# Two token tiles read the first feed-forward's weights in one pass, and the first tile's attention is moved to a stretch of its own

### What does this kernel compute?

```python
x = x + 0.5 * rms_norm(swiglu(rms_norm(x, ln_ffn1_pre), w_ffn1_in, w_ffn1_out), ln_ffn1_post)
xn = rms_norm(x, ln_mix_pre)
q_swa, k_swa, v_swa, q_mem, x_rnn, g_rnn = split(xn @ w_in)
o_swa = sink_softmax(q_swa k_swa^T, window of 128, 8 heads on 2 kv heads) @ v_swa
o_mem = softmax(q_mem mk^T, 256 memory rows, 4 heads) @ mv
h     = rg_lru(causal_conv(x_rnn))
x = x + rms_norm(concat([o_swa, o_mem, h * gelu(g_rnn)]) @ w_out, ln_mix_post)
x = x + 0.5 * rms_norm(swiglu(rms_norm(x, ln_ffn2_pre), w_ffn2_in, w_ffn2_out), ln_ffn2_post)
# swiglu(x) = (silu(gate) * up) @ w_out, with gate, up = split(x @ w_in)
```

### What does the change do?

Tile 1's input slots of feed-forward 1 are put among tile 0's, four slots of one and four of the other in turn, on the same ring slabs; the slabs are let go after tile 1, and the separate load of these weights from scratch for tile 1 is left out. The order becomes: input slots of both tiles, output slots of tile 0, `MEM`, output slots of tile 1, `MP` of tile 0, a new stretch `AP` of 12 points with tile 0's attention and recurrence, `MO` of tile 0, and on as before. Tile 1's gated products lie in mixer buffers that are unused until then (`gT_1`). In `AP` the scores go over three pairs of PSUM banks and two buffers of P. Tile 1's rows are loaded at the start; the conversions of the second feed-forward's weights, the gain vectors and the first norms are issued at other points.

```diff
+    gT_1 = [mixT[:, c, :] for c in range(8)]
+    for t in (rg_u[:], rg_r[:], rg_i[:], rg_a[:], rg_g[:, 0, :], rg_g[:, 1, :], hbuf[:]):
+        gT_1 += [t.bitcast(BF16)[:, h * NT:(h + 1) * NT] for h in range(2)]
...
+    P_1 = gflat[:, 0:1024].rearrange("p (h k) -> p h k", h=4)
...
-    POINTS = f_points(0, 0) + [("MEM", 0, 0, 0)] + [("MP", 0, 0, g) for g in range(16)]
+    POINTS = [("F", 0, ti, t) for k in range(0, NFC, 4) for ti in range(2) for t in range(k, min(k + 4, NFC))]
+    POINTS += f_points(0, 0)[NFC:] + [("MEM", 0, 0, 0)] + f_points(0, 1)[NFC:]
+    POINTS += [("MP", 0, 0, g) for g in range(16)] + [("AP", 0, 0, k) for k in range(12)]
     for ti in range(NTILES):
-        if ti < NTILES - 1:
+        if 0 < ti < NTILES - 1:
             POINTS += f_points(0, ti + 1)
...
-    for ti in range(2):
-        weave(f_points(0, ti + 1), ti, *DENSE)
+    ALONE = (list(range(12)), (3, 2, 1, 0), ((1, 2, 3, 4, 5, 6, 7, 8), (7, 8, 9, 10, 11, 12, 13, 14)))
+    weave([("MP", 0, 0, g) for g in (10, 12, 14)] + [("AP", 0, 0, k) for k in range(12)], 0, *ALONE)
+    weave(f_points(0, 2), 1, *DENSE)
...
+    for s in range(4):
+        k = ("F", 0, 0, s // 2 * 2)
+        norm(k, k, ("F", 0, 0, 2 + s // 2), "f1", 1, s)
...
-        return ti > 0 if fi == 0 else 0 < ti < NTILES - 1
+        return ti > 1 if fi == 0 else 0 < ti < NTILES - 1
+
+    GPOST_AT = [("F", 0, 0, 8), ("F", 0, 1, 24), ("AP", 0, 0, 6)]
...
     SEQ += [(0, p) for p in f_pieces(0)] + [(0, ("w", 0, h, 0)) for h in range(2)] + [(0, ("m", 0, c, 0)) for c in range(6)]
     for ti in range(NTILES):
-        if ti < NTILES - 1:
+        if 0 < ti < NTILES - 1:
             SEQ += [(ti + 1, p) for p in f_pieces(0)]
...
+    def use(fi, ti):
+        return 0 if fi == 0 and ti == 1 else ti
+
+    def g_at(fi, ti, fc):
+        return gT_1[fc] if (fi, ti) == (0, 1) else gT[:, fc, :]
...
+    def score_bank(ti, u):
+        return [0, 2, 4][u % 3] if ti == 0 and u > 2 else 4
+
+    def P_of(ti, u):
+        return P_1 if ti == 0 and u % 2 else P[:]
...
-            if fc % 2:
+            if fc % 2 and (fi, ti) != (0, 0):
                 for h in range(2):
...
-                        done_with(ti, ("i", fi, fc // 2, h), up_mm, key)
+                        done_with(use(fi, ti), ("i", fi, fc // 2, h), up_mm, key)
...
-                at = ("F", 0, 0, 24 + j) if j < EARLY else ("F", 0, 1, (j - EARLY) * 17 // 10)
+                at = ("F", 0, 0, 22 + j) if j < 8 else ("F", 0, 1, 14 + j) if j < 16 else ("AP", 0, 0, 2 * (j - 16))
...
-        for n in TOUCH[:4]:
+        for n in TOUCH[:8]:
...
-        for s in range(4):
-            load_x(0, s)
+        for ti in range(2):
+            for s in range(4):
+                load_x(ti, s)
```

More of the change, by code:

```diff
@@ L23 @@
 RING = 15
-EARLY = 6
 class Sig:
@@ L143, in emit @@
     hlast = sb("hlast", [128, 2])
[L144 to L147, removed]
+    rg_u, rg_r, rg_i, rg_a = [sb("rg_" + k, [128, NT]) for k in "uria"]
     rg_ub = sb("rg_ub", [128, NT], BF16)
@@ L187, in emit @@
     gates_in = sig("gates_in")
-    gpost_in = sig("gpost_in")
+    gpost_in = [sig("gpost_in%d" % i) for i in range(3)]
     rgc_act = sig("rgc_act")
@@ L284, in emit @@
     for ti in range(NTILES):
-        after = ("MO", 0, ti - 1, 0) if ti else ("MEM", 0, 0, 0)
+        after = ("MEM", 0, 0, 0) if ti == 0 else ("MP", 0, 0, 0) if ti == 1 else ("MO", 0, ti - 1, 0)
         for s in range(3):
@@ L292, in emit @@
         if ti == 0:
-            norm(after, after, ("MP", 0, 0, 0), "mx", 0, 3)
+            norm(after, after, ("F", 0, 1, 22), "mx", 0, 3)
             AT[after].append(("post", "f1", S, 0))
-            norm(after, after, ("MP", 0, 0, 0), "mx", S, 0)
-            for s in range(4):
-                k = [0, 4, 7, 10][s]
-                norm(("MP", 0, 0, k), ("MP", 0, 0, k + 1), ("MP", 0, 0, [4, 7, 10, 14][s]), "f1", 1, s)
+            norm(after, after, ("F", 0, 1, 22), "mx", S, 0)
+        elif ti == 1:
+            norm(("MP", 0, 0, 1), ("MP", 0, 0, 2), ("MP", 0, 0, 4), "mx", 1, 3)
         else:
@@ L331, in tanh_gate @@
     def tanh_gate(fi, ti):
-        return ti > 0 if fi == 0 else 0 < ti < NTILES - 1
-    XBUF = {("f1", 0): 0, ("mx", 0): 1, ("mem", 0): 0, ("f1", 1): 0}
-    b = 1
+        return ti > 1 if fi == 0 else 0 < ti < NTILES - 1
+    GPOST_AT = [("F", 0, 0, 8), ("F", 0, 1, 24), ("AP", 0, 0, 6)]
+    XBUF = {("f1", 0): 0, ("f1", 1): 1, ("mx", 0): 1, ("mem", 0): 0}
+    b = 0
     for ti in range(NTILES):
@@ L468, in x_of @@
         kind, ti, s = key
-        if kind == "mem" or (kind == "f1" and 0 < ti < S):
+        if kind == "mem" or (kind == "f1" and 1 < ti < S):
             return xs[:]
@@ L481, in unit, with P_last @@
         return ("swa", u // 3, u % 3) if u % 3 < 2 else ("mem", u // 3, 0)
+    def score_bank(ti, u):
+        return [0, 2, 4][u % 3] if ti == 0 and u > 2 else 4
+    def P_of(ti, u):
+        return P_1 if ti == 0 and u % 2 else P[:]
+    def P_last(ti, u):
+        if ti == 0:
+            return (0, u - 2) if u > 1 else None
+        return (ti, u - 1) if u else (ti - 1, 11 if ti > 1 else 10)
     def unit_chunks(u):
@@ L544, in qk @@
             kind, s, j = unit(u)
-            for b in (4, 5):
+            sb_ = score_bank(ti, u)
+            for b in (sb_, sb_ + 1):
                 banks.claim(pe, b, (exp_done, (ti, u, 3)))
@@ L557, in qk @@
                 for kv in range(2):
-                    pe.matmul(ps[:, 4 + kv, 0:512 - m0], lhsT=ident[:], rhs=mask[:].rearrange("p a b c -> p (a b c)")[:, m0:512], start=True, stop=False)
+                    pe.matmul(ps[:, sb_ + kv, 0:512 - m0], lhsT=ident[:], rhs=mask[:].rearrange("p a b c -> p (a b c)")[:, m0:512], start=True, stop=False)
                 for cl in range(2):
@@ L561, in qk @@
                         pr = slice(kv * 64, (kv + 1) * 64)
-                        m = pe.matmul(ps[:, 4 + kv, cl * 256:cl * 256 + s * 128 + 256 - k0], lhsT=mixT[pr, 2 * j + cl, tc], rhs=kT[pr, k0:s * 128 + 256],
+                        m = pe.matmul(ps[:, sb_ + kv, cl * 256:cl * 256 + s * 128 + 256 - k0], lhsT=mixT[pr, 2 * j + cl, tc], rhs=kT[pr, k0:s * 128 + 256],
                                       start=False, stop=cl == 1)
@@ L570, in qk @@
                         pr = slice(pm * 64, (pm + 1) * 64)
-                        m = pe.matmul(ps[:, 4 + pm, cm * 256:(cm + 1) * 256], lhsT=mixT[pr, 4 + cm, tc], rhs=mkT[pr, cm, :], start=True, stop=True)
+                        m = pe.matmul(ps[:, sb_ + pm, cm * 256:(cm + 1) * 256], lhsT=mixT[pr, 4 + cm, tc], rhs=mkT[pr, cm, :], start=True, stop=True)
             qk_mm.then_inc(m, (ti, u))
@@ L578, in p_transposes @@
                 for h in range(4):
-                    m = pe.transpose(out=psb[:, (blk * 4 + h) * 128:(blk * 4 + h + 1) * 128], in_=P[:, h, blk * 128:(blk + 1) * 128], identity=ident[:])
+                    m = pe.transpose(out=psb[:, (blk * 4 + h) * 128:(blk * 4 + h + 1) * 128], in_=P_of(ti, u)[:, h, blk * 128:(blk + 1) * 128], identity=ident[:])
             pt_mm.then_inc(m, (ti, u))
@@ L608, in gate @@
             ub_done.wait_ge(pe, (ti, c))
+            set_up.wait_ge(pe, "all")
             m = pe.matmul(ps[:, 6, :], lhsT=wbd[:, gi, c, :], rhs=rg_ub[:], start=True, stop=True)
@@ L751, in in_slot @@
                     p = ("i", fi, fc // 2, kc // 4)
-                    wait_slab(ti, p)
+                    wait_slab(use(fi, ti), p)
                     k = part * 256 + (fc % 2) * 128
-                    m = pe.matmul(ps[:, b, :], lhsT=slab(ti, p)[:, kc % 4, k:k + 128], rhs=buf[:, kc, :], start=kc == 0, stop=kc == 7)
+                    m = pe.matmul(ps[:, b, :], lhsT=slab(use(fi, ti), p)[:, kc % 4, k:k + 128], rhs=buf[:, kc, :], start=kc == 0, stop=kc == 7)
                 if part == 0:
@@ L766, in in_slot @@
                         k = part * 256 + (fc % 2) * 128
-                        m = pe.matmul(ps[:, 6 - part, fc * DB:(fc + 1) * DB], lhsT=slab(ti, p)[:, kc % 4, k:k + 128], rhs=xnT_s[:, kc, :],
+                        m = pe.matmul(ps[:, 6 - part, fc * DB:(fc + 1) * DB], lhsT=slab(use(fi, ti), p)[:, kc % 4, k:k + 128], rhs=xnT_s[:, kc, :],
                                       start=kc == 0, stop=kc == 7)
@@ L787, in out_slot @@
                     up_done.wait_ge(pe, (fi, ti, fc))
-                wait_slab(ti, p)
-                m = pe.matmul(ps[:, b, :], lhsT=gT[:, fc, s * 128:(s + 1) * 128], rhs=slab(ti, p)[:, fc % 2, half * 512:(half + 1) * 512],
+                wait_slab(use(fi, ti), p)
+                m = pe.matmul(ps[:, b, :], lhsT=g_at(fi, ti, fc)[:, s * 128:(s + 1) * 128], rhs=slab(use(fi, ti), p)[:, fc % 2, half * 512:(half + 1) * 512],
                               start=fc == 0, stop=fc == NFC - 1)
@@ L792, in out_slot @@
                     slab_used.then_inc(m, (ti, p))
-                    done_with(ti, p, slab_used, (ti, p))
+                    done_with(use(fi, ti), p, slab_used, (ti, p))
             if half:
@@ L796, in out_slot @@
```

(59 more changed lines are left out.)

### What did one profiled run look like?

How to read it: one execution, slowest core, us unless ns; L and a number is a source line. 1 busy time by engine, 2 the same in 40 slices (tenths; PEclk the granted TensorE clock), 3 DMA queues, 4 the chain that set the end, 5 groups by cost and what they waited for, 6 DMA issues and landing times.

```text
span 2654.9 us, 40494 instructions; the slowest of 8 cores (2637.8 to 2654.9 us)
## 1 busy us (share of the span) xinstructions
PE 2422.9 (91%) x13725; PEld 1134.0 (43%) x13725; DVE 1192.5 (45%) x2039; ACT 995.4 (37%) x2041; POOL 216.3 (8%) x535
## 2 busy tenths in 40 slices
PE   5846968789999999999999999999999999999898
PEld 2413423444444444444444444444444444444343
DVE  1102444322564546456454546455454546456422
ACT  2113533421354434355334524354334524355311
POOL 2101102101002000010001000010001000100100
PEclk9968989899999999999999999999999999999999
DMA  9999876657533427164545427254634436343441
GB/s 196 219 218 198 132 228 116 155 175 207 199 112 127 159 104 246 65 214 152 172 160 158 177 88 257 82 200 143 202 124 152 163 102 244 111 144 112 143 142 59
DMA packets 115032, 421.78 MB, mean 159 GB/s; under 512 B 14672, under 2 KB 15600, under 8 KB 114448
## 3 DMA queue, kind: packets, MB, share of 16 engines
q1 hardware_dynamic: 103904, 371.18, 40.8%
q0 software_dynamic: 10208, 46.14, 12.1%
q10 hardware_dynamic: 720, 1.87, 0.3%
HBM read 419.32 MB, written 59.51 MB: 180 GB/s over the span
## 4 chain that ended last, share of the span: by engine, by line
PE 81%; DMA 4%; ACT 4%; another core or an unknown queue 4%; issue 3%; DVE 2%; POOL 1%; SPq 0%; ACTq 0%; DVEq 0%; POOLq 0%
PE ps L754 41%; PE ps L789 23%; PE ps L861 5%; PE ps L832 4%; PE psb L539 2%; DMA ring<-w_ffn_in 2%; PE psb L579 1%; PE ps L558 1%; ACT P L986 1%; PE ps L594 1%; PE ps L807 1%; ACT xn L962 1%; ACT junk L949 1%; DMA scr_m<-ring 1%
## 5 line engine op out<-in xcount | busy, mean ns | idle before, releaser
L754 PE MATMUL ps<-xnT,ring 128*128 128x512 bf16 x5632 | 1269.5, 382 | 37.7 <-DMA ring<-scr_i 18.9
L754 PEld LDWEIGHTS ps<-xnT,ring 128*128 128x128 bf16 x5632 | 539.1, 98 | 684.0 <-issue 79.3
L789 PE MATMUL ps<-ring,gT 128*128 128x512 bf16 x2816 | 628.5, 381 | 36.6 <-DMA ring<-w_ffn_out 36.6
L789 PEld LDWEIGHTS ps<-ring,gT 128*128 128x128 bf16 x2816 | 271.7, 98 | 364.3 <-issue 51.7
L1145 ACT ACTIVATE th<-ps 128x512 f32<-128x512 f32 x286 | 171.4, 599 | 500.7 <-PE ps L754 488.5
L1458 DVE SCALAR_TENSOR_TENSOR th<-th,ps 128x512 f32<-128x512 f32 x286 | 196.5, 687 | 326.2 <-ACT th L1145 325.4
L972 ACT ACTIVATE junk<-ps 128x1024 bf16<-128x1024 f32 (+1 forms) x99 | 101.3, 1023 | 479.5 <-PE ps L789 386.5
L1260 DVE TENSOR_TENSOR tmp<-ps,gpost 128x1024 f32<-128x1024 f32 (+1 forms) x99 | 121.0, 1222 | 333.6 <-ACT junk L972 330.2
L1462 DVE SCALAR_TENSOR_TENSOR gT<-th,ps 128x512 bf16<-128x512 f32 x286 | 196.8, 688 | 75.5 <-PE ps L754 56.7
L986 ACT ACTIVATE P<-ps,soft 128x256 bf16<-128x256 f32 (+1 forms) x384 | 175.9, 472 | 117.3 <-PE psb L579 48.6
L1570 POOL TENSOR_TENSOR small<-small,cols 128x1 f32<-128x1 f32 (+1 forms) x200 | 40.3, 202 | 2157.1 <-ACT junk L972 1474.1
(11 more groups left out here) (188 smaller groups left out, 1464.6 us busy)
## 6 DMA issues: line engine op xcount, KB each, us to landing
ring<-scr_i SPq DMA_DIRECT2D x330, 512.0 KB, 7.1
ring<-scr_o SPq DMA_DIRECT2D x154, 512.0 KB, 4.2
ring<-scr_m SPq DMA_DIRECT2D x42, 512.0 KB, 6.9
x_res<-x_prompt SPq DMA_DIRECT2D x32, 512.0 KB, 8.6
y_prompt<-x_res SPq DMA_DIRECT2D x32, 512.0 KB, 3.0
xs<-x_prompt SPq DMA_DIRECT2D x28, 512.0 KB, 5.5
ring<-scr_z SPq DMA_DIRECT2D x28, 512.0 KB, 4.3
ring<-w_ffn_in POOLq DMA_DIRECT2D x22, 512.0 KB, 39.4
```

Of the source, the lines that this page charges most:

```text
L754: m = pe.matmul(ps[:, b, :], lhsT=slab(ti, p)[:, kc % 4, k:k + 128], rhs=buf[:, kc, :], start=kc == 0, stop=kc == 7)
L789: m = pe.matmul(ps[:, b, :], lhsT=gT[:, fc, s * 128:(s + 1) * 128], rhs=slab(ti, p)[:, fc % 2, half * 512:(half + 1) * 512], start=fc == 0 ...
```

### How long did it take before?

| what | us |
|---|---|
| three executions, median (lowest, highest) | 2744.45 (2650.1, 2763.42) |
| the profiled execution, its own time | 2656.39 |
| its span on the slowest core (core 3) | 2654.9 |
| spans of the eight cores | 2637.8 to 2654.9 |
| TensorE busy in that span | 2422.9 (91%) |
| VectorE, ScalarE, GpSimd busy | 1192.5, 995.4, 216.3 |
| mean granted TensorE clock, core 3 | 0.967 |

### What did the forecast say?

TensorE was taken to bound the kernel nearly everywhere except its start. Stages summed to 502 us against 547; with 7 us taken back, about 38 us were saved, so 2656 less 38 gave 2618 us, range 2585 to 2730.

### Faster or slower?

Run time went down by 1.0%.

The changed kernel takes 0.9899 of the time before (interval 0.9862 to 0.9936), about 27 us less: its profiled execution took 2622.36 us against 2656.39, its fastest 2614.12 against 2650.1. The median of all 16 executions, 2640.11 us against 2654.5 for the 16 of before, holds some in which a die ran at a much lower clock, which the ratio leaves out, while small differences of clock between the dies (0.966 against 0.971 in the profiled execution after) stay in it.

A forecast was written before the change was run, and what follows sets the result against it.

The forecast's parts named there:

- The sum: Stage times added from 37 us to feed-forward 2 of tile 0: 502 us against 547 before the change.
- 100 us for tile 0's input slots: Start of the kernel: tile 0's input slots and the samples keep their 100 us, TensorE busy for 87.
- 85 for tile 1's: Shared pass: tile 1's 22 input slots at 3.47 us and a short gap add about 85 us, ending near 222.
- my start of the sum at 37 us: Start of the kernel: all that the change moves was said to lie between 37 and 547 us.
- the output weights would then have arrived: End of both tiles' input slots, near 222 us: tile 0's output weights were said to be there by then.
- tile 0's outputs and the samples 48 us: After the input slots: tile 0's eight output slots 38 us and the samples' 10, reaching 270 us.
- The memory: Between tile 0's and tile 1's output slots: claimed to take 6 us.
- Tile 1's output slots and tile 0's projection: After the memory: output slots 39 us, covering norms that left TensorE idle, to 315; projection about 33, to 348.
- Attention alone I estimated at 60 us: After tile 0's projection: a ring of VectorE, ScalarE and TensorE, about 5 us a unit, some 60 us with recurrence, to 408.
- The projections and the samples I kept at 94 us: After attention: output projection, next projection and samples keep their 94 us, reaching 502 us.
- The 7 us that I took back: Added back because output slabs fill the ring longer, delaying the projection's last weights, and two tiles' rows load first.
- The way I named for it to end slower: Attention alone takes 110 us instead of 60, remaining weight conversions pushed against feed-forward 2: about 2670 us; slower had chance 0.08.

The follow-up runs named there:

- the kernel with 33 copies: The changed kernel plus 33 DRAM-to-DRAM copies of 512 KB from the prompt, one per point from tile 1's output slots on; 1.0135 of the time before.

### Why was the prediction right, and where its terms were off?

The prediction said 2618 us, 38 us less than before, most likely within 2%. The profiled execution took 2622.36 us and the ratio is 0.9899, about 27 us. The sum was made on core 3; there the span fell by 42.8 us, and on cores 0 to 3 feed-forward 2 of tile 0 begins 37.4 us earlier in the mean. The direction and the size hold.

**The main cause.** The kernel is about 1% faster because TensorE no longer waits for transfers ahead of feed-forward 2. One pass over the first feed-forward's weights gives it tile 1's products to do while tile 0's output weights come in, and tile 1 reads no slabs back from scratch (33 of 512 KB). On core 3 it waited 76.9 us for transfers in this stretch before, 36.6 of them for the output weights and 18.9 for the slabs from scratch, and not at all after. Against that, attention alone leaves it idle for 32 of 61 us. The difference, about 44 us, is what was gained there (43.0). Tile 0's output stretch with the samples fell from 94 us to 58, its clock rising from 0.74 to 0.94. It was not the other edits of the start: alone they gave 0.2%, with the wait for the output weights left at 36.2 us. Attention, moved by itself in the kernel before, cost 54 us; the rest of the change is thus worth about 80 us, and the net is what attention leaves. That the gain also needs free DMA engines behind the pass shows by putting bytes back: 20 copies of 512 KB, begun at about 280 us, cost the whole gain (1.010 of before), and with GpSimd's one wait for a samples' transfer out of the way still 37 us.

**Step by step, on core 3.** I kept 100 us for tile 0's input slots, added 85 for tile 1's, and had both done near 222 us; they were done at 211. Three of these 11 us are my start of the sum at 37 us, where the products begin at 34 after and at 33.5 before; the others are idle time among tile 0's input slots (TensorE busy for 90 of 100.5 us before, for 169 of 177 in the shared pass). I said that the output weights would then have arrived: right, TensorE's output products show no idle time. I gave tile 0's outputs and the samples 48 us: they took 58. That term failed because I had not followed the memory rows, whose second half comes through the one row buffer only after the first is scaled, at a DMA share of 0.96; TensorE's transposes waited for it. With those rows loaded during the input slots the stretch took 49 us and feed-forward 2 began 9.9 us earlier. The memory took 13 us, not 6, its end waiting for the samples' norm (7.2 us, a wait that stood in the kernel before too). Tile 1's output slots and tile 0's projection took 42 and 35 us, not 39 and 33. Attention alone I estimated at 60 us, twelve units at 5; it took 61, TensorE busy for 29 at a clock of 0.56, near the lower of its two levels (1.2 of 2.4 GHz). That is partly luck: only ten of the twelve units' maxima fall in the stretch, so a unit took nearer 6 us. Of that clock: the Trainium skill, "TensorE: Matmul & The Clock Gate", "Part 1: The HAM clock gate", has it set by how busy the array has been recently; the trace agrees, 0.56 here, 0.98 in the shared pass where it is busy for 169 of 177 us. The projections and the samples I kept at 94 us: they took 83, with a DMA share of 0.45 where there had been 0.69, and the wait of 7.3 us for the samples' key cache is gone. The 7 us that I took back for late projection weights did not come: the projection waited for no weights. Late and early terms cancel, which is luck: feed-forward 2 begins at 503.9 us, where my sum had 502 before the 7 us.

**What the sum did not see.** It priced the order, and tile 1's slots without a wait for slabs, but gave the emptier DMA queues behind them nothing; yet they decide whether the rest holds. The way I named for it to end slower (attention at 110 us, conversions pushed against feed-forward 2) did not come: attention took 61. The runs with copies (1.004 to 1.0135 of before) lost in another place, the first output projection. What carried most of the delay was not TensorE waiting for weights but GpSimd, which issues the converting transfers and computes the norms' roots in one program order. The Trainium skill, "DMA: Bandwidth & Descriptors", section "Anatomy of one DMA — SWDGE (gpsimd) path", says that DMA engines do not wait on semaphores, the issuing sequencer does. The trace agrees: with the copies and the moved wait, GpSimd stood 92.3 us (core 2, 355 to 480 us; 34.4 in the changed kernel) in front of one line of transfers until slabs were stored, and TensorE waited 21.1 us (core 3) for the norm behind it.

Open: no run shared the pass and yet read the slabs a second time without charging something else. The copies read and write DRAM, and their packets' summed time on core 2 rose by 44 us in one run and by 96 in the other, where 33 slab reads take about 51. So what the order and the bytes are worth apart is known only as the waits that went, 36.6 us and 18.9 on core 3. Why core 0 gained 24 us and core 1 52 is in part the memory rows (with them early, feed-forward 2 begins at 493 to 497 us on all eight cores) and beyond that was not followed.

### What carries over to other kernels?

Where a first pass over weights waits for its transfers, look for a second tile that can use the same slabs: it fills the wait and takes the second read out of the queues; here, with a DMA share near 0.9 until the next stage, bytes put back there cost the whole gain. Price what has to move out of the way by a run of that move alone (here 54 us), because work woven among another stage's products can cost far less there (here 19 us) than by itself (74). An engine that both issues guarded transfers and computes something small that others wait for has to be read as a queue: a late store there is a late norm.

### What did the runs show of the hardware that was not expected?

VectorE's four scalings of one attention unit, 0.87 us together elsewhere in the stretch, took 2.80 us once, on the kernel after, while GpSimd ran two memsets of 1.80 us. The lines of core 3 from 408 to 416 us (start, us, engine, instruction):

```profile
409.78 1.80 POOL L1631 MEMSET gT<- 128x2048 bf16 x1
...
411.06 2.80 DVE L1349 TENSOR_SCALAR P<-P,soft 128x256 bf16<-128x256 bf16 x4
411.52 1.80 POOL L1632 MEMSET gT<- 128x2048 bf16 x1
```

It happened in the one unit that met the memsets, on all eight cores alike (longest single scaling 2342 to 2346 ns; the median on core 3 is 281), and before, where the memsets came after attention, the longest was 307 ns. The Trainium skill, "SBUF — State Buffer", section "SBUF: two separate sides", says that whichever of the two starts first holds a shared port pair for its whole instruction while the other is fully blocked. The trace agrees, with a single scaling at 2345 ns beside memsets of 1.80 us; it adds that this scaling, begun during the first memset, ended only behind the second (413.4 us), so the wait was not over with one instruction of the other engine. That the memsets hold up attention was not tried by moving them.

A DRAM copy of 512 KB whose rows are joined went in packets of 32 KB at 2.56 us each (core 3 of the kernel with 33 copies), a slab read in packets of 4 KB at 0.19 us: by bytes the former cost about 1.7 times as much (2.56 us against 8 x 0.19).
